# A second load of the page table for the quarter-row gather indices, in place of twelve of sixteen VectorE copies

## The diff under test

In layer 0 the SyncE queue loads the page table a second time, directly into `idx_q`: 64 small DMAs (eight repeats `h`, eight batches `b`), each of 4 partitions x 4 elements of 4 bytes, issued between the load of `q1` and the load of `kv1`. They fill partitions 0 to 31; three copies on VectorE repeat these on the other three groups of 32 partitions. The sixteen copies from `idx` are gone, and the arithmetic on `idx` moves ahead of the wait for the new load.

```diff
@@ -533,6 +533,13 @@
                                      allow_slow_non_contiguous=True).then_inc(*S.inc(sp, "pages_in", 16))
                     S.phase(sp, "loop", l)
                 query_cols(1)
+                if l == 0:
+                    S.phase(sp, "pro")
+                    for h in range(8):
+                        for b in range(NB):
+                            sp.dma_start(idx_q[h:32:8, b, :], ins["page_table"][b, :].rearrange("(s k) -> k s", k=4),
+                                         allow_slow_non_contiguous=True).then_inc(*S.inc(sp, "pages_in_q", 16))
+                    S.phase(sp, "loop", l)
                 cols_of("kv1", w_in, O_KV + 256)
                 cols_of("kv2", w_in, O_KV + 512)
                 cols_of("kv0", w_in, O_KV)
@@ -1920,12 +1927,12 @@
                     tt(dwin[:, :], dwin[:, :], table_tmp[:, 0:512], ALU.add)
                     tt(dnew[:, :, :].rearrange("p a n -> p (a n)"), dnew[:, :, :].rearrange("p a n -> p (a n)"), table_tmp[:, 512:576], ALU.add).then_inc(*S.inc(dv, "tables"))
                     dv.wait_ge(*S.at(dv, "pages_in", 128))
-                    for part in range(4):
-                        for sg in range(4):
-                            last = copy(idx_q[32 * part:32 * part + 32, :, sg], idx[32 * sg:32 * sg + 32, :])
+                    tsc(idx[:, :], idx[:, :], float(HV), ALU.mult, h8_c, ALU.add)
+                    dv.wait_ge(*S.at(dv, "pages_in_q"))
+                    for part in range(1, 4):
+                        last = copy(idx_q[32 * part:32 * part + 32, :, :], idx_q[0:32, :, :])
                     last.then_inc(*S.inc(dv, "table_step"))
                     dv.wait_ge(*S.last(dv, "table_step"))
-                    tsc(idx[:, :], idx[:, :], float(HV), ALU.mult, h8_c, ALU.add)
                     tsc(idx_q[:, :, :], idx_q[:, :, :], 4.0 * HV, ALU.mult, quarter_c, ALU.add).then_inc(*S.inc(dv, "tables"))
                     dv.wait_ge(*S.at(dv, "dnew_done", 1))
                     dv.nop().then_inc(*S.inc(dv, "layer_done"))
```

## The computation

```python
h = rmsnorm(x, g_attn)
(q_a, kv_cmp, kv_slc, kv_win, gate_a, q_b, k_b, v_b, r_b, lr_b, merge) = jnp.split(h @ w_in, SPLIT_IDX, axis=-1)
...
# page_table: (DEC_BATCH=8, PAST_LEN // PAGE_SIZE = 16) int32
past_cmp = cache_kv_cmp[l][page_table].reshape(bs, -1, 2, NSA_KV_GROUPS, HEAD_DIM)
past_slc = cache_kv_slc[l][page_table].reshape(bs, -1, 2, NSA_KV_GROUPS, HEAD_DIM)
```

## Where the time went without the edit

| | |
|---|---|
| median of three runs | 2347.55 us (2344.45 to 2349.01) |
| the profiled execution, its own time | 2349.01 us |
| its span | 2347.3 us |
| PE busy | 2309.4 us, 98% of the span |
| DVE busy | 798.8 us, 34% |
| ACT busy | 459.0 us, 20% |
| POOL busy | 154.7 us, 7% |
| chain that ended last | PE 95%, DVE 3%, ACT 1%, issue 1% |

### One profiled run, no edit

The page is one execution under the profiler, slowest core; times in us unless marked ns, Lnnn a source line. Parts: engine busy times, 40 slices in busy tenths (PEclk is TensorE's granted clock), DMA queues, the critical chain, the costliest instruction groups (busy, mean ns, idle before and its releaser), DMA issues.

```text
span 2347.3 us, 29620 instructions
## 1 busy us (share of the span) xinstructions
PE 2309.4 (98%) x12487; PEld 1857.3 (79%) x12487; DVE 798.8 (34%) x1844; ACT 459.0 (20%) x941; POOL 154.7 (7%) x245
## 2 busy tenths in 40 slices
PE   8999999999999999999999999999999999999999
PEld 7787766778888888888888877667888888888887
DVE  4664546444132222200036554564431332222000
ACT  2222235421011111110012222354110111111000
POOL 5130010010000000000022200000100000000000
PEclk9999999989999999999999999999899999999999
DMA  6773621013222222212384626111212222222222
GB/s 169 246 261 126 249 75 37 22 54 101 67 71 72 72 72 72 69 53 74 80 272 151 230 93 266 55 37 37 88 63 73 72 72 72 72 72 63 65 75 75
DMA packets 195080, 237.49 MB, mean 101 GB/s; under 512 B 39807, under 2 KB 174464, under 8 KB 192192
## 3 DMA queue, kind: packets, MB, share of 16 engines
q1 hardware_dynamic: 176104, 133.11, 19.2%
q0 software_dynamic: 18400, 102.36, 11.8%
q10 hardware_dynamic: 444, 0.12, 0.0%
HBM read 222.76 MB, written 21.11 MB: 104 GB/s over the span
## 4 chain that ended last, share of the span: by engine, by line
PE 95%; DVE 3%; ACT 1%; issue 1%; DMA 0%; DVEq 0%; SPq 0%; ACTq 0%
PE PS L826 54%; PE PS L1440 14%; PE PS L848 6%; PE PS L938 5%; PE PS L874 3%; PE PS L1200 2%; PE PS L1211 2%; PE PS L426 2%; PE PS L1135 1%; DVE arena L1803 1%; ACT arena L1471 1%; PE PS L1354 1%; PE PS L1146 1%; PE PS L1340 0%; PE PS L953 0%
## 5 line engine op out<-in xcount | busy, mean ns | idle before, releaser
L826 PE MATMUL PS<-hT,ring 128*128 128x272 f32 x4352 | 1007.3, 393 | 2.6 <-DVE small L2269 1.9
L826 PEld LDWEIGHTS PS<-hT,ring 128*128 128x128 f32 x4352 | 824.2, 190 | 178.6 <-issue 10.4
L1471 ACT ACTIVATE arena<-PS 128x256 f32<-128x256 f32 (+10 forms) x323 | 151.6, 502 | 1152.5 <-PE PS L826 560.1
L1440 PE MATMUL PS<-arena,ring 128*128 128x272 f32 x1408 | 323.7, 392 | 0.0
L1440 PEld LDWEIGHTS PS<-arena,ring 128*128 128x128 f32 x1408 | 267.2, 190 | 54.8
L1794 DVE TENSOR_TENSOR arena<-PS,arena 128x544 f32<-128x544 f32 (+3 forms) x124 | 75.5, 619 | 397.2 <-PE PS L826 381.8
L826 PE MATMUL PS<-arena,ring 128*128 128x272 f32 x768 | 177.2, 393 | 3.2 <-DVE arena L1794 3.2
L1800 DVE SCALAR_TENSOR_TENSOR arena<-arena,prm 128x32 f32<-128x32 f32 (+1 forms) x176 | 88.1, 501 | 248.8 <-ACT arena L1471 245.5
L826 PEld LDWEIGHTS PS<-arena,ring 128*128 128x128 f32 x768 | 145.8, 190 | 33.9 <-DVE arena L1794 4.0
L1794 DVE TENSOR_TENSOR xT<-PS,xT 128x544 f32<-128x544 f32 x32 | 23.2, 725 | 386.2 <-PE PS L1440 303.2
L848 PE MATMUL PS<-ring,hT 128*128 128x256 f32 x640 | 146.9, 390 | 0.6 <-ACT qT L1471 0.6
(11 more groups left out here) (310 smaller groups left out, 1651.0 us busy)
## 6 DMA issues: line engine op xcount, KB each, us to landing
ring<-in_w_up_dram SPq DMA_DIRECT2D x88, 512.0 KB, 4.6
ring<-in_w_in_dram SPq DMA_DIRECT2D x68, 512.0 KB, 4.8
ring<-in_w_down_dram SPq DMA_DIRECT2D x32, 384.0 KB, 3.5
ring<-in_w_down_dram SPq DMA_DIRECT2D x32, 320.0 KB, 4.4
arena<-in_state_kv_win_dram POOLq DMA_DIRECT2D x4, 2048.0 KB, 8.5
ring<-in_w_out_dram SPq DMA_DIRECT2D x16, 512.0 KB, 4.1
out_dram<-in_state_kv_win_dram POOLq DMA_DIRECT2D x2, 4064.0 KB, 40.3
ring<-in_w_in_dram SPq DMA_DIRECT2D x16, 256.0 KB, 4.9
```

Of the source, the lines that this page charges most:

```text
L826: mm = pe.matmul(PS[0:m, b + a, 0:HALF], weight(k), rhs(k)[:, HALF * a:HALF * a + HALF], start=(k == 0), stop=(k == nk - 1))
L1440: mm = pe.matmul(PS[:, b + a, 0:HALF], w[:, k, :], aT[:, 11 * half + k, HALF * a:HALF * a + HALF], start=(half == 0 and k == 0), stop=(hal ...
L1471: return nc.scalar.activation(out, in_, func, **kw)
```

## On the chip

New time over old: 1.0101, so slower.

| | before | after |
|---|---|---|
| median of four runs | 2346.31 us (2344.45 to 2349.01) | 2371.29 us (2366.37 to 2372.39) |
| the profiled execution, its own time | 2349.01 us | 2378.32 us |
| its span | 2347.3 us | 2376.4 us |

The ratio is 1.0101 (95% interval 1.0083 to 1.012): 25.0 us slower. The profiled execution of the kernel after took 7.0 us more than its median. Lines that stood at L826, L848 and L858 in the kernel before are L833, L855 and L865 here.

What follows compares the result with a forecast made beforehand. The prediction took TensorE to bound the stage, with the saved VectorE copies giving nothing and kv1 landing in time. The sum was 0, with about 1 us for a near miss: 2349 us, range 2344 to 2361 us.

Steps and rivals of the forecast that it cites:

- What bounds the stage: Layer 0 start: TensorE bounds, running product to product; VectorE idles 20.16 us, so the sixteen copies removed (3.10 us) give nothing.
- The time to spare: SyncE queue ahead of kv1: the 64 issues may take 22.7 us in all, 0.355 us each, before TensorE waits.
- The price of one issue: SyncE queue: each new 16-element load takes 0.29 to 0.35 us, the 64 together 18.6 to 22.4 us.
- other side: SyncE queue: at 0.6 to 0.7 us each, kv1 lands 16 to 22 us late, about 2366 us; slower 0.27.
- The gathers: After the index load, landing near 42 to 45 us: gathers start within a few microseconds of where they did.

## Looking back

### Why the prediction was wrong

**The main cause.** The change put 64 small page-table loads on the SyncE queue ahead of kv1, the third weight. Each occupied the queue for 0.62 us (the median) and they followed each other every 0.68 us on average, 43.57 us in all, so that kv1 was issued at 63.21 us where it had been issued at 19.66 us. TensorE stood idle for 22.04 us until it landed, and its products started 20.5 us later than before. Three runs bear it out from different sides. The kernel before with only the 64 loads added, read by nobody, lost 34.5 us (2382.12 us). The change with the same bytes in eight loads took 2345.80 us against 2347.60 us before (ratio 0.9998, interval 0.9987 to 1.0008). The change with kv1 issued ahead of the 64 loads lost 10.8 us in place of 25.0 us, in waits for later weights (2.3 us for kv2, the next one, and 6.8 us for gl, a later one).

**What bounds the stage: right.** The prediction said that TensorE bounds it, that the VectorE copies saved (sixteen go, three come) are off the path, and that VectorE has idle time of 20 us behind them. With eight loads in place of 64 and the changed VectorE side, VectorE idled 22.3 us behind its index work, and the time did not move. In the kernel after, VectorE waited 24.17 us for the new index load and still idled 25.49 us, as TensorE, which it waited for, was late itself.

**The time to spare: right, as far as it was tested.** The prediction worked out 22.7 us that the issues may take before TensorE waits. With 32 such loads, read by nobody, 21.63 us of issues, the kernel took 2349.00 us against 2348.98 us; with 64 that write neighbouring partitions, 23.57 us of issues, it took 2349.92 us (ratio 1.0002, interval 0.9992 to 1.0011); with 43.22 us of issues the loss was 34.5 us. The 23.57 us are a little above the 22.7 us; in that execution the issues began at 19.96 us and TensorE came to kv1 only at 49.62 us, and with these two figures the same sum gives 24.0 us. No run lies between 23.57 and 43.22 us, so the limit is known no closer than that.

**The price of one issue: wrong, and this is the step that failed.** The prediction took 0.29 us from two other small loads of the same queue, of layer parameters, and expected the new ones to be close to that because they have 16 elements each; the page-table loads already there, with 128 elements, took 0.70 us each. Measured: 0.68 us from one issue to the next for 16 elements, and 0.70 us for 128 when eight loads did the work. What the old and the new page-table loads share is where they write: partitions that lie 8 apart. In a kernel that issued the forms side by side, 4 partitions that lie 8 apart took 0.622 us with 4-byte pieces and 0.577 us with 16-byte rows; 4 neighbouring partitions took 0.308 and 0.295 us; one row took 0.252 us. With only the partitions changed to neighbours, 64 unread loads of the same bytes took 23.57 us of the queue in place of 43.22 us, and cost nothing. The parameter loads write neighbouring rows: they were the wrong form to take a price from, and the nearest row in form and place, the page-table loads just ahead, had the right one. The prediction held this case as its strongest other side, with 2366 us, and gave slower 0.27; the measured 2371.29 us lies above its range.

**The gathers: wrong, and the error did not add to the loss.** The prediction had the gathers on the GpSimd queue start within a few microseconds of where they did, at 46 us. They started at 66.31 us, since they wait for the same loads. That kept them out of the way of kv1, which TensorE had 5.4 us after its issue. With the 64 loads read by nobody, the gathers started at 46.25 us, kv1, issued at 63.74 us, came 17.7 us after its issue, and the kernel lost 34.5 in place of 25.0 us.

**What the other side's sum left out: about 5 us.** From the start of the kv1 products to that of the kv2 products TensorE took 24.2 us, against 19.3 us before. The products of kv1 took 17.2 us of that from their first start to their last end, 1.8 us more than the 15.5 us before. That goes with the clock: late in the idle stretch it was granted at half, the lower of its two levels, 1.2 GHz, and it was back at full speed when the products had been running for 5 us:

```profile
60.00:68.00 8.00, 0.00 (x0) 0.00 (x0) 0.76 (x4) 0.00 (x0) 1.39 (x2) 0.50 0.48 142
68.00:72.00 4.00, 3.37 (x20) 1.84 (x21) 0.00 (x0) 0.38 (x1) 3.08 (x4) 0.50 1.08 360
72.00:76.00 4.00, 4.00 (x18) 3.42 (x16) 0.00 (x0) 0.00 (x0) 3.08 (x4) 0.85 1.05 397
76.00:80.00 4.00, 4.00 (x20) 3.54 (x19) 0.00 (x0) 0.00 (x0) 3.05 (x4) 1.00 1.03 390
```

These are windows of the kernel after; behind the length stand the busy times of TensorE's products, its weight loads, VectorE, ScalarE and GpSimd, then the granted clock, the DMA share and GB/s. With the loads read by nobody, where the clock was at half in the same way, the kv1 products took 16.8 us, 1.3 us more than before. The Trainium skill, in "TensorE: Matmul & The Clock Gate", section "Part 1: The HAM clock gate", says that the default state of the clock is throttled and that activity releases it. The trace agrees: 0.50 at the end of the idle stretch and in the first products, 1.00 from 76 us on. The other 3.1 us stand between the end of the kv1 products and the start of those of kv2, which lie 7.0 us apart in place of 3.8 us. ScalarE took up the kv1 result only at 89.05 us, though the products ended at 85.87 us, and the record names no releaser on this core. TensorE, too, stopped twice in its next products, for 1.01 us each time and with no releaser in the profile (the second stop is shown):

```profile
88.79 1.31 PE L833 MATMUL PS<-kbT,mean_h 128*128 128x272 f32 x5 [1.01 <-issue]
...
89.05 1.02 ACT L1478 ACTIVATE kv_kT<-PS 128x1024 f32<-128x1024 f32 x1 [18.04 <-remote]
```

The same happens once more in this execution, in layer 1, where the trace falls back by 4.4 us. There the stop is followed by a granted clock of 0.57 to 0.58 from 1230 to 1234 us:

```profile
1228.11 0.49 PE L833 MATMUL PS<-hT,ring 128*128 128x272 f32 x1 [0.99 <-issue]
...
1229.76 0.62 ACT L1478 ACTIVATE qbT<-PS 128x544 f32<-128x544 f32 x1 [3.75 <-remote]
```

Both stops come about when the last gather of the layer ends, with the DMA engines full (a mean busy share of 1.0). The release is put down to `remote`, which is another core or an unknown queue. No other trace, of the kernel before or of a variant, has a wait that is put down to it, though all have the gathers. So it may belong to this execution, which took 7.0 us more than the median, and not to the change. What held the two engines was not tried and stays open.

The parts add up only roughly, as a trace is one execution. In the trace of the change, 20.5 us for the late start and 1.8 us for the slower products make 22.3 us of the 25.5 us at kv2, while the medians differ by 25.0 us. With the loads read by nobody, 81.39 - 48.09 = 33.3 us and 1.3 us make 34.6 us at kv2, beside 34.5 us between the medians. That match is partly luck: the same trace ends only 2377.5 - 2347.3 = 30.2 us behind the one before, since the kernel before ran its products from 178 to 184 us at a granted clock of 0.50 in its profiled execution, and this one ran the same products at 1.00, which took 3.3 us off the distance. Later stretches of half clock that differ between the two make up the rest.

### What to carry to other kernels

A queue that issues loads in program order is a resource on the critical path of whatever stands behind: take the time between the issue of the next weight and the moment it is wanted, less its landing, and divide it by the price of one issue, with that price read from a load that writes the same partition pattern. Where many small loads are needed, put a dimension more into each of them: eight loads did here at no cost what 64 did for 25 us. In "Perfetto Trace Analysis", section "What 'DMA-bound' means", the Trainium skill counts as a limit of its own the case in which the issuing engine's track is solid with DMA slices, and calls that window descriptor generation, not data movement; the trace agrees, with 43.57 us of issues end to end at 1 GB/s of traffic or less in most of it.

### What the runs showed of the hardware

The time that SyncE spends on issuing a small load depended on its partitions more than on its bytes or its pieces. The medians were 0.58 to 0.62 us to 4 partitions that lie 8 apart, 0.295 to 0.308 us to 4 neighbours, and 0.252 us to one partition. With 128 pieces of 4 bytes to partitions 8 apart the median issue took 0.622 us, as with 16 pieces. Eight small issues to neighbours in a row took 0.25 to 1.14 us each, and what slowed them is not shown. A weight half of 512 KB landed in a median of 17.1 us when it was issued while the gathers had the DMA engines full, against 5.7 us in the kernel before, where it was issued ahead of all gathers.
